# Matmuls of two constant matrices issued ahead of twelve long TensorE waits in a hybrid decoder layer

## The diff under test

A helper issues `count` matmuls of the two constant 128x128 matrices `ident` and `tri` (float32) into a bank that is not in use. Nothing reads the result. It is called at twelve places, with 12 to 50 matmuls each, 324 in all. At two of them a wait is also put ahead of the call that lets the bank come free, and at one the order of two waits is turned.

```diff
+def busy(pe, m, bank, count):
+    for _ in range(count):
+        pe.matmul(m.bank[:, bank, 0:128], m.ident[:], m.tri[:], start=True, stop=True)
...
@@ project, start of the TensorE program @@
+            busy(pe, m, 0, 18)
@@ mixer_b @@
+            busy(pe, m, 5, 12)
             pe.wait_ge(s_ld, 48)
             pe.transpose(m.bank[:, 5, 0:8], lbr, m.ident[0:8, 0:8]).then_inc(s_lt, 1)
...
             pj.on_tensor(pe, 5)
+            pe.wait_ge(s_pr, 4 * nl + 4)
+            busy(pe, m, 5, 36)
             pe.wait_ge(s_q2, 2)
-            pe.wait_ge(s_pr, 4 * nl + 4)
...
             pj.on_tensor(pe, 3)
+            pe.wait_ge(s_ke, 6)
+            busy(pe, m, 5, 40)
             pe.wait_ge(s_ke, 8)
             pe.wait_ge(s_vin, 16)
@@ mixer_c, prompt @@
         pj.on_tensor(pe, 4)
+        pe.wait_ge(s_rd, nu)
+        busy(pe, m, 0, 50)
         pe.wait_ge(s_yc, 1)
@@ mixer_c, sample @@
             pj.on_tensor(pe, 2)
+            busy(pe, m, 5, 20)
             pe.wait_ge(s_p, 1)
@@ merge, start of the TensorE program @@
+            busy(pe, m, 7, 50)
@@ project_out, start of the TensorE program @@
+            busy(pe, m, 7, 12)
@@ route, start of the TensorE program @@
+            busy(pe, m, 0, 20)
             pe.wait_ge(s_ld, 64)
@@ experts @@
+            busy(pe, m, 4, 34)
             rows_T(1)
...
             rows_T(2)
+            busy(pe, m, 4, 20)
             activated_T(1)
```

## The program it belongs to

```python
u = x @ prm['w_in']
ya, ... = _mamba2(...)          # mixer A
yb, ... = _hgrn2(...)           # mixer B
yc, ... = _dilated_mixer(...)   # mixer C
merged = ga * (ya @ w_branch_a) + gb * (yb @ w_branch_b) + gc * (yc @ w_branch_c)
x = _layernorm(DEEPNORM_ALPHA * x + merged @ w_out, ln1_g, ln1_b)
f = _moe(x, router_w, router_b, moe_w1, moe_b1, moe_w2, moe_b2)   # 32 experts, top 4
x = _layernorm(DEEPNORM_ALPHA * x + f, ln2_g, ln2_b)
```

## Baseline

| what | before |
|---|---|
| time, median of 3 runs | 2726.24 us (2718.66 to 2733.15) |
| profiled execution: span | 2717.1 us |
| mean granted TensorE clock | 0.905 |
| TensorE matmul busy | 2327.7 us (86%) |
| VectorE busy | 1794.0 us (66%) |
| ScalarE busy | 1359.0 us (50%) |
| mean DMA rate | 226 GB/s |

### One profiled run, no edit

One profiled execution on the slowest core, in us unless ns is written; L12 is line 12 of the kernel. 1 busy time (PEld: TensorE's weight loads), 2 busy tenths in 40 slices (PEclk: granted clock), 3 DMA queues, 4 the chain that ended last, 5 costly groups with the idle time before them and its releaser, 6 DMA issues. The chain is left out here.

```text
span 2717.1 us, 35503 instructions
## 1 busy us (share of the span) xinstructions
PE 2327.7 (86%) x13371; PEld 2018.9 (74%) x13371; DVE 1794.0 (66%) x1721; ACT 1359.0 (50%) x1292; POOL 306.6 (11%) x214
## 2 busy tenths in 40 slices
PE   6998888688679896578835999999999999999985
PEld 6997877688667796578634778777777787787771
DVE  2217454758663354435455888888888898998875
ACT  1115454263251362133304777777777777777751
POOL 0000112016000000100221011111111111111110
PEclk8889989899887897789956999999999999999996
DMA  3213225661434634173235899999999999999955
GB/s 112 63 43 108 63 80 156 206 208 56 129 110 126 200 95 151 45 249 117 78 110 196 342 379 367 368 367 367 375 372 372 368 372 369 379 373 380 366 228 212
DMA packets 292458, 615.25 MB, mean 226 GB/s; under 512 B 25972, under 2 KB 186144, under 8 KB 258764
## 3 DMA queue, kind: packets, MB, share of 16 engines
q1 hardware_dynamic: 259036, 554.68, 56.9%
q0 software_dynamic: 12112, 34.30, 3.3%
q10 hardware_dynamic: 21216, 24.95, 2.6%
HBM read 549.86 MB, written 66.64 MB: 227 GB/s over the span
## 5 line engine op out<-in xcount | busy, mean ns | idle before, releaser
L2531 DVE TENSOR_TENSOR ew_lo<-ew_raw,ew_hi 128x2048 fp32r<-128x2048 f32 x384 | 875.1, 2290 | 143.7 <-ACT ew_hi L2580 142.4
L2580 ACT CAST ew_hi<-ew_raw 128x2048 fp32r<-128x2048 f32 x384 | 733.0, 1916 | 290.7 <-PE bank L2483 224.4
L369 PE MATMUL bank<-x_hi,p_hi 128*128 128x256 f32 (+1 forms) x1184 | 370.7, 313 | 86.8 <-DVE p_lo L347 61.9
L369 PE MATMUL bank<-x_lo,p_hi 128*128 128x256 f32 (+1 forms) x1184 | 356.6, 301 | 0.0
L369 PE MATMUL bank<-x_hi,p_lo 128*128 128x256 f32 (+1 forms) x1184 | 355.0, 300 | 0.0
L369 PEld LDWEIGHTS bank<-x_hi,p_hi 128*128 128x128 f32 x1184 | 247.9, 209 | 107.7 <-issue 74.9
L2483 PE MATMUL bank<-ew_hi,ex_hi 128*128 128x512 f32 x1024 | 279.6, 395 | 0.4 <-DVE ex_lo L2536 0.4
L2483 PE MATMUL bank<-ew_hi,ex_lo 128*128 128x512 f32 x1024 | 275.5, 391 | 0.0
L2483 PE MATMUL bank<-ew_lo,ex_hi 128*128 128x512 f32 x1024 | 275.1, 391 | 0.0
L369 PEld LDWEIGHTS bank<-x_lo,p_hi 128*128 128x128 f32 x1184 | 247.7, 209 | 2.1 <-issue 2.1
L369 PEld LDWEIGHTS bank<-x_hi,p_lo 128*128 128x128 f32 x1184 | 246.0, 208 | 0.0
(11 more groups left out here) (487 smaller groups left out, 3870.3 us busy)
## 6 DMA issues: line engine op xcount, KB each, us to landing
ew_raw<-in_moe_w SPq DMA_DIRECT2D x384, 1024.0 KB, 6.6
p_raw<-in_w_in SPq DMA_DIRECT2D x74, 512.0 KB, 4.1
columns<-p_out ACTq DMA_DIRECT2D x74, 260.0 KB, 2.2
pa_w_raw<-in_w_in SPq DMA_DIRECT2D x10, 1024.0 KB
combine_arena<-choice_out SPq DMA_DIRECT2D x4, 2048.0 KB, 19.3
mg_gate<-columns SPq DMA_DIRECT2D x24, 260.0 KB, 4.3
cs_kv<-in_cache_kv_w SPq DMA_DIRECT2D x3, 2048.0 KB, 9.9
rows<-p_rows ACTq DMA_DIRECT2D x20, 256.0 KB
```

Of the source, the lines that this page charges most:

```text
L369: last = pe.matmul(out[:, 0:b - a], w[:, i % 3, k, :], x[:, k, a:b], start=(k == 0 and j == 0), stop=(k == KT - 1 and j == 2))
L2531: dve.tensor_tensor(m.w_lo[:, p % RING, :], m.raw[:, p % RAW, :], m.w_hi[:, p % RING, :].bitcast(F32), ALU.subtract).then_inc(s_lo, 1)
L2580: act.copy(m.w_hi[:, p % RING, :], m.raw[:, p % RAW, :]).then_inc(s_hi, 1)
```

## Expected

After each restart the bound is TensorE if its work is dense, else an operand split or softmax. About seven places of 1.7 to 2 us, the rest half or nothing, leave about 14 us: 2712 us, range 2696 to 2726 us.

## Timing with the edit

New time over old: 0.9965, so close to no change.

The changed kernel took 2714.95 us (median of 20 runs, 2705.23 to 2727.37) against 2723.49 us before (20 runs, 2711.51 to 2733.33): a ratio of 0.9965, interval 0.9951 to 0.998, or 5 to 13 us less. The profiled execution spans 2713.0 us, at a mean granted clock of 0.921 (0.905 before).

The account below looks back on a forecast made before the run.

Parts of the forecast that it names:

- Mechanism: After idle times of some 7 to 44 us TensorE restarts at the lower clock; a warm start is worth about 1.7 us.
- the total: Over the whole kernel, about 14 us saved, for a time of 2712 us.
- Which places pay: Of the twelve places of constant matmuls, about seven lie on the path, at 1.7 to 2 us each.
- first projection: Counted on the path: its slow stretch of about 3.8 us takes about 2.1 us at the faster pace, about 1.7 us gained.
- the later two of mixer B: Two calls in mixer B's stage, counted on the path at 1.7 to 2 us each.
- merge: Counted on the path: a clock of 0.67 over 8 us means 5.3 us at the lower level, about 2 us gained.
- routing: The call ahead of the router's matmuls, counted on the path at 1.7 to 2 us.
- the experts' start: Counted on the path: a clock of 0.75 means 4 us slow in that window and more before, about 2 us gained.
- the combine: The call after the last expert, counted on the path at 1.7 to 2 us.
- the rest: Places not counted on the path: half the gain or nothing, as TensorE soon waits again for a split or a load.
- Size of a place: One warm start at any of the twelve places gives 1.7 to 2 us, read from the first projection's matmul pace.
- They cost nothing while they end before the wait: The 324 added matmuls are free if they end before the wait they precede; waits of 17.5 and 43.9 us leave room.

## Afterwards

### Why the prediction was right, and which steps of it missed

**The main cause.** The kernel became 0.35% faster (0.2 to 0.5%) mainly because four of the twelve calls let TensorE restart at the full clock in places where it alone sets the pace: the start of mixer B (2.7 us), the router's matmuls (3.2 us) and the two restarts of the expert stage (3.5 and 4.0 us), 13.3 us together in the trace. With these four calls alone the kernel took 2709.71 us against 2727.02 us, a ratio of 0.9948 (0.992 to 0.9975): as far as the intervals tell, no less gain than with all twelve. That it is the clock was shown by constant matmuls of 8 columns in place of 128: the first 6 us of the router and of both restarts of the experts then had a clock of 0.50, as before, the router's matmuls took as long as before, the two restarts gained 0.8 and 0.4 us, and the kernel took 2747.5 us against 2728.42 us. For the start of mixer B it is shown less cleanly: it gained 1.3 us with the 8-column matmuls, at a clock of 0.73, and in two profiles without any call there it took 1.1 us less and 0.1 us more than before.

**Mechanism: right; the total: in part luck.** The prediction said that TensorE restarts at the lower clock after an idle time, that matmuls ahead of the end of the wait would warm it, and that this counts only where TensorE's own work is next on the path. The forecast was 2712 us, and 2714.95 us were measured. The saving was 8.5 us (5 to 13) where 14 were expected; the level came closer than that because the kernel before had 2723.49 us over 20 runs and not the 2726.24 us of the three runs that the forecast started from. And two errors offset each other: too many places were counted, and too little was taken for those that paid.

**Which places pay: wrong for several.** The prediction counted seven: first projection, the later two of mixer B, merge, routing, the experts' start and the combine.
- The first projection gave nothing. Its 18 constant matmuls ended 3.7 us ahead of the real work, and the clock fell 0.6 us after that work began. With 36, which fill the wait to its end, the clock stayed at 1.00; the first 7 us then gained 1.8 us and the next 12 us gave 1.5 back in a fall of the clock under narrow matmuls.
- The later two of mixer B gave nothing, the first one did. The call of 36 gained 0.9 us, as much as one profile without it did. The call of 40 stood where TensorE had neither been idle nor lost the clock (1.00 before), in front of a wait that was already over, and delayed the next matmuls by 8.9 us; the wait for VectorE behind them, 13.9 us before, shrank to 6.3 us, so that 1.3 us of the delay remained, and the gain was gone.
- The merge restarted at 1.00 and gained 1.3 us in its first 6 us of work. Then it waits for VectorE's split of the weights: that wait grew from 0.6 to 3.0 us, and behind it the clock fell (0.57 over 4 us, 1.00 before). Up to a matmul 73 us after its first the merge took 2.6 us longer than before; in two other kernels with 128-column matmuls there it took 1.5 and 2.8 us longer, in three profiles without that call 0.1 to 0.9 us. So this call cost about 1 to 2 us.
- The combine gained 4.0 us in its first matmuls, but the call outlasted its wait and began them late; with the last expert's end about 1 us remained.
- Routing and the experts' start paid, and the call before the first activation, which wasn't counted by itself, paid most, after an idle time of only 5.5 us.
- The output projection, counted among the rest, can pay. Its 12 constant matmuls ended 2.3 us ahead of the work in the changed kernel and gave 0.4 us; they gave 1.9 us where they ended 0.8 us ahead (a kernel with the two calls of the experts left out), and so did 22 that filled the wait to its end.

**Size of a place: too small where it paid.** The prediction took 1.7 to 2 us for each; the four places gave 2.7 to 4.0 us. It scaled the 3.8 us that the first projection spent at the lower clock, and for the experts it took a window from 1456 us on, which holds the last 4 us of the slow stretch. The lower clock had lasted longer: from the restart at 1450 to about 1460 us, and all of the 8 us from 1486 us on:

```profile
1450.00:1458.00 8.00, 7.46 (x20) 0.50 0.46 172
1486.00:1494.00 8.00, 8.00 (x22) 0.50 0.22 68
```

(windows of the kernel before: us, TensorE busy, granted clock, DMA share, GB/s). So the expected 14 us have their like in 13.3 us from four places, not in seven of 2 us; the whole saving was 8.5 us.

**"They cost nothing while they end before the wait": incomplete.** Besides the two calls that came too late (the 40 of mixer B, 8.9 us, and the combine, 2.3 us) and the merge's, which lengthened a later wait, some ended too early. Where the constant matmuls ended within 1.9 us of the next work, the first 6 us of that work had a clock of 0.98 to 1.00 in the profile of the changed kernel, but for the router's 0.79, where the clock fell 3.5 us into its matmuls of 32 columns; where 2.2 to 4.7 us lay between, it was 0.50 to 0.72. The boundary is not sharp. With the two expert calls alone, 0.9 us lay between in two profiles, and the first call gave 1.9 to 2.1 us in place of 3.5; and in the kernel whose calls were lengthened, the 36 of mixer B ended 2.3 us ahead and were followed by 1.00.

**What remains open.** The eight other calls together gained nothing in the median. The merge's call cost 1 to 2 us of the 5 us that separate 13.3 from 8.5; whether the others cost the rest can't be told, since the intervals of the four calls and of all twelve overlap. Nor is it settled whether the loop over the experts gives back some of the 7.5 us gained at its start. With the two expert calls alone the kernel was 4 to 5 us below before in the median, in two times 12 runs (ratios 0.999, 0.9969 to 1.0012, and 0.9975, 0.9953 to 0.9997).

### What to carry to other kernels

Warm TensorE only ahead of a wait behind which it is itself the bound (here for stretches of 14 to 31 us where it paid), and size the call so that it ends with the wait: too early and the clock can fall again, too late and the work is delayed. Judge each place in the trace by a stretch that reaches past the next waits for other engines, not by the clock at the restart: three restarts at the full clock brought nothing (the second call of mixer B, the first projection with the longer call, and the merge, whose next wait ate the gain and cost more). One profile each for before and after doesn't size such a change: the pair differed by 13.5 us at the third expert and by 4.1 us at the end, with only the combine's call between the two.

### What the runs showed of the hardware

The run-to-run spread of this kernel goes with TensorE's clock: in 47 runs of the kernel before, with 2714.4 to 2745.7 us, time and mean granted clock have a correlation of -0.92, and 0.001 of clock goes with 2.5 us. The program alone doesn't set it: stretches without any change differ between profiles by several microseconds (235 to 440 us: 3.2 to 8.6 us shorter in all seven other profiles than in that of before), and waits of 1.9 us in the loop over the experts are followed by a fall of the clock in some turns only.

The Trainium skill says in "TensorE: Matmul & The Clock Gate", Part 1, that the activity window behind the clock is free-running and doesn't start with the kernel, so that the same kernel sees different numbers of slow matmuls. The trace of the changed kernel fits that: of two experts after equal waits of 1.9 us, one (at 2096.8 us) took 35.8 us and the other (at 1688.1 us) 37.4 us.

Matmuls of 8 columns did not bring the clock up: at the merge 100 of them took 21.5 us at 0.50 throughout, where 100 of 128 columns took 13.6 us at a mean of 0.83.
